# A different first place in the ring of expert rows, for the first tile and for the sample

## The chip, the cores and the metric

The program runs on one core of a Trainium2 chip, and the metric is the device time of one execution in microseconds. The engines of the core work side by side and meet at semaphores: TensorE (PE, with its weight loads PEld), VectorE (DVE), ScalarE (ACT), GpSimd (POOL) and SyncE (SP). Transfers run on 16 DMA engines, and POOL issues the gathers that this text is about.

## The reference, cut to what matters

One step of a hybrid decoder layer is computed for 1024 prompt tokens and 32 sample tokens: projection, a state-space group and an attention group, an output projection, and then the expert mixer, in which each token picks 16 of 16384 experts for each of 8 heads.

```
s1, i1 = lax.top_k(s[:, :, 0], PEER_TOPK)
s2, i2 = lax.top_k(s[:, :, 1], PEER_TOPK)
...
idx = jnp.take_along_axis(cidx, pos, axis=-1)
g = jax.nn.softmax(sc, axis=-1)
u = expert_u[idx]
act = jax.nn.gelu(jnp.einsum('thkd,td->thk', u, xt), approximate=False)
vv = expert_v[idx]
return jnp.einsum('thk,thkd->td', (g * act), vv)
```

So for every token 128 rows `u` and 128 rows `v` of 1024 floats are fetched by index. That fetching, and what is done with the rows, is the mixer stage.

## The kernel before, in words

The stage `experts` treats the prompt as eight tiles of 128 tokens (tiles 0 to 7) and the sample as tile 8 (`LAST`). POOL issues one gather, a **call**, for every 128 rows: 128 calls for each of the tiles 0 to 7, and 32 for the sample, numbered through as `c` (`FIRST_CALL[1]` is 128, `FIRST_CALL[4]` is 512, `FIRST_CALL[8]` is 1024). Two calls are a **pair**, and PE uses a pair in one go.

- Tiles 0 to 3 and the sample are **full** tiles. A call brings `u` and `v` of 128 experts, 128 x 2048 floats (1.05 MB), into one place of `ring`, which has room for 8 (`RING`). DVE forms the dot products with the tokens (L3038), ACT turns them into the small matrices `diag` (L2965 to L2974), and PE multiplies the `v` half into `acc` (L3112, for the sample L3106) and counts the pair in `v_used`.
- Tiles 4 to 7 fetch from a second table, `expert_vh`, which PE has computed densely during tiles 1 to 3 (the matmuls of L2176, stored by SP from `ex_wo`). Their calls bring 1184 to 1280 floats a row into the same memory, cut into 12 smaller places.
- At a change of tile, PE copies the new tile's tokens into rows (L2505, for the sample L2492), DVE and ACT take them (L2520, L2528), `out_vector` and `out_scalar` read the old tile's sums out of `acc` (L2559, L2567) after DVE has done the new tile's second call and ACT its first pair, and only then does PE seed `acc` for the new tile (L3092, for the sample L3087).
- During tile 0 only seven of the eight places carry calls. The eighth, `spare`, holds `mixed[0]` and `mT`, in which the later tiles' tokens are prepared beside tile 0 (`ahead_tensor` and its companions). SP parks the results in memory; `m_parked`, `mT_parked` and `m_turned` say when `spare` is done with.

POOL's calls are one queue, written in the order of `c`. Which place a call takes is decided by `place_of`, and `freed_by` finds the last earlier call whose place overlaps it; before a call POOL waits until PE has used the pair of that call. A call that waits holds up every call behind it, whatever place those have.

Of the kernel before, what the change touches and what calls it, by code (L numbers as in the profile page):

```python
# [15 lines left out]
D = 1024  # L16
# [1603 lines left out]
def experts(nc, t):  # L1620
# [4 lines left out]
    RING = 8  # L1625
# [8 lines left out]
    LAST = NT - 1  # L1634
    FULL = 4
    TILE_CALLS = [SLOTS] * LAST + [QUADS]
    FIRST_CALL = [sum(TILE_CALLS[:k]) for k in range(TILES + 1)]
# [9 lines left out]
    def is_full(k):  # L1647
        return k < FULL or k == LAST

    def tile_of(c):  # L1650
        return next(k for k in range(TILES) if c < FIRST_CALL[k + 1])

    def place_of(c):

        k = tile_of(c)
        i = c - FIRST_CALL[k]
        if k == 0:
            slot, size = i % (RING - 1), 2 * D
        elif k < FULL or k == LAST:
            slot, size = (c - FIRST_CALL[1 if k < FULL else LAST]) % RING, 2 * D  # L1660
        else:
            slot, size = (c - FIRST_CALL[FULL]) % SMALL_RING, SMALL
        return slot + (0 if is_full(k) else RING), slot * size, size

    def row_of(k, j):

        at = k - FULL
        if at < 2:
            return at * P + j * SUB, V_AT + D
        return V_AT, V_AT + D + (at - 2) * P + (j + 1) * SUB  # L1670

    PLACES = [place_of(c) for c in range(FIRST_CALL[TILES])]
    USES = [sum(1 for b in range(c + 1) if PLACES[b][0] == PLACES[c][0]) for c in range(FIRST_CALL[TILES])]

    def freed_by(c):

        at, end = PLACES[c][1], PLACES[c][1] + PLACES[c][2]
        over = [b for b in range(max(0, c - 64), c) if PLACES[b][1] < end and at < PLACES[b][1] + PLACES[b][2]]
        return max(over) if over else None
    with ExitStack() as ctx:  # L1680
# [105 lines left out]

        came = [st.pool_sem(f"came{k}") for k in range(RING + SMALL_RING)]
        ring_flat = ring[:].rearrange("p r d -> p (r d)")
        spare = ring_flat[:, (RING - 1) * 2 * D:RING * 2 * D]
        mixed = [spare[:, 0:D], m[:]]  # L1790
        mT = spare[:, D:2 * D].rearrange("p (c q) -> p c q", q=P)
        mT4 = wo_flat[:, 0:KT * 4 * P].rearrange("p (c q) -> p c q", q=4 * P)
# [654 lines left out]
        def fold_out(eng, c):  # L2447

            if c in (1, 3):
                eng.wait_ge(fold_taken[1], c // 2 + 1)  # L2450
            else:
                eng.wait_ge(fold_taken[0], c // 2 + 1 if c < 4 else c - 1)
# [386 lines left out]
        with nc.Block() as block:  # L2839
# [58 lines left out]
            @block.gpsimd  # L2898
            def _(pool):
                pool.iota(iota_i, pattern=[[1, TOPK]], base=0, channel_multiplier=0).then_inc(iota_up, 1)  # L2900
                fold_out(pool, 2 * PH - 1)
                for k in range(TILES):
                    if k < LAST:
                        pool.wait_ge(idx_ready, GRP * GRP * k)
                    else:
                        pool.wait_ge(few_idx, 1)
                    for i in range(TILE_CALLS[k]):
                        c = FIRST_CALL[k] + i
                        if k == 0 and i % QUADS == 0:
                            pool.wait_ge(idx0, GRP * GRP * (i // QUADS + 1))  # L2910
                        if c == FIRST_CALL[1] + RING - 1:
                            pool.wait_ge(m_parked, 16 * (FULL - 1))
                            pool.wait_ge(mT_parked, 16 * (LAST - 2))
                            pool.wait_ge(m_turned, LAST)
                        if c == FIRST_CALL[FULL]:
                            for n in range(2):
                                pool.wait_ge(h_out[n], 16 * BLOCKS // 2)
                        if freed_by(c) is not None:
                            pool.wait_ge(v_used, freed_by(c) // PAIR + 1)
                        slot, at, _ = PLACES[c]  # L2920
                        index = bass.IndirectOffsetOnAxis((idx_cur[k % 2] if k < LAST else idx_few)[:, i:i + 1], 0)
                        if is_full(k):
                            pool.indirect_dma_start(ring_flat[:, at:at + 2 * D], None, t["expert_uv"], index).then_inc(  # L2923
                                came[slot], 16)
                        else:
                            first, end = row_of(k, i % GRP)
                            pool.indirect_dma_start(ring_flat[:, at:at + end - first], None, t["expert_vh"], index,  # L2927
                                                    element_offset=first).then_inc(came[slot], 16)
# [220 lines left out]
def program(nc, t):  # L3149
    with ExitStack() as ctx:  # L3150
        held = Stage(nc, ctx, "md")
        mid = {"qT": held.sb("qT", [P, HD, SEQ]), "kT": held.sb("kT", [P, HD, SEQ]), "few_T": held.sb("few_T", [P, 2, P])}
        project(nc, t, mid)
        attend(nc, t, mid)
    experts(nc, t)
# [83 lines left out]
```

## Time and profile before

| what | value |
|---|---|
| median of 3 runs | 3404.69 us (3402.88 to 3407.35) |
| the profiled execution's own time | 3401.94 us |
| its span in the trace | 3399.8 us |
| mean granted TensorE clock | 0.902 of full speed |
| PE, DVE, ACT, POOL busy | 84%, 50%, 26%, 35% |
| DMA, mean over the span | 357 GB/s |

The mixer stage begins its calls at 831 us and lasts to the end. The shares are means over stages that have different limits, so the table says which engines are much used, and not which of them is waited for at a given place.

### The profile page before, as it was taken

How to read it: one execution, taken by the hardware profiler on the slowest of the kernel's cores; microseconds unless marked ns; L12 is line 12 of the kernel's file. 1: busy time of each engine (PE TensorE's matmuls, PEld its weight loads, DVE VectorE, ACT ScalarE, POOL GpSimd, SP SyncE). 2: the span in 40 equal slices, each digit the busy share in tenths (PEclk: the TensorE clock that was granted, in tenths of full speed). 3: DMA queues.
4: the chain of work that ended last, by engine and by line, in shares of the span. 5: the costliest groups of instructions: out<-in, count | busy, mean ns of one | idle time of the engine just before them, and what ended most of it. 6: DMA issues, size and time to landing. Idle time of an engine off the chain costs nothing. (4 is left out here: it accounts for less than half of the span.)

```text
span 3399.8 us, 35716 instructions
## 1 busy us (share of the span) xinstructions
PE 2851.9 (84%) x11604; PEld 1080.6 (32%) x11604; DVE 1710.2 (50%) x4812; ACT 872.1 (26%) x2506; POOL 1191.9 (35%) x1243
## 2 busy tenths in 40 slices
PE   8999967869667739999999999999966776757985
PEld 3456533335222203333333333333311110102322
DVE  4335335544768735664356643575346372732335
ACT  2222214423343422223222332223200000012214
POOL 0000003310233324333233332333356666754552
PEclk9999987989878759999999999999998796958997
DMA  3399739965899989999999999999999999999997
GB/s 107 105 335 346 253 98 326 346 218 205 326 360 387 412 367 421 418 412 422 391 404 414 412 418 385 407 409 416 422 400 418 417 416 412 415 410 353 417 364 319
DMA packets 294500, 1214.07 MB, mean 357 GB/s; under 512 B 33893, under 2 KB 73530, under 8 KB 224338
## 3 DMA queue, kind: packets, MB, share of 16 engines
q0 software_dynamic: 165008, 917.14, 66.6%
q1 hardware_dynamic: 124010, 286.33, 23.4%
q10 hardware_dynamic: 5296, 8.32, 0.7%
q8 instruction: 92, 1.51, 0.2%
q14 instruction: 94, 0.77, 0.1%
HBM read 1150.20 MB, written 133.10 MB: 377 GB/s over the span
## 5 line engine op out<-in xcount | busy, mean ns | idle before, releaser
L2923 POOL DMA_INDIRECT ex_ring<-in_expert_uv,ex_idx_cur x512 | 566.6, 1107 | 1163.0 <-PE ex_acc L3112 984.9
L3038 DVE CUSTOM_DVE_ANT_0 ex_ring<-ex_ring,ex_rows 128x1024 f32<-128x1024 f32 x544 | 664.6, 1223 | 615.4 <-DMA ex_ring<-in_expert_uv,ex_idx_cur 575.5
L2176 PE MATMUL ex_pt<-ex_wo 128*128 128x512 f32 x2048 | 919.1, 597 | 2.5 <-DMA ex_wo<-in_uT 2.5
L3112 PE MATMUL ex_acc<-ex_ring,ex_diag 128*32 128x512 f32 x4096 | 632.6, 698 | 268.9 <-DVE ex_diag L3045 178.7
L2927 POOL DMA_INDIRECT ex_ring<-mid_expert_vh,ex_idx_cur x512 | 489.6, 956 | 308.6 <-PE ex_acc L3112 196.9
L2176 PEld LDWEIGHTS ex_pt<-ex_wo 128*128 128x128 f32 x2048 | 381.5, 190 | 526.0 <-issue 521.3
L3045 DVE SCALAR_TENSOR_TENSOR ex_diag<-ex_ring,ex_gate_cur,ex_pick_row 128x32 f32<-128x32 f32 x512 | 127.5, 252 | 445.5 <-DMA ex_ring<-mid_expert_vh,ex_idx_cur 367.5
L3112 PEld LDWEIGHTS ex_acc<-ex_ring,ex_diag 128*32 128x32 f32 x4096 | 88.0, 115 | 736.6 <-DVE ex_diag L3045 396.4
L2194 ACT ACTIVATE ex_wo<-ex_pt 128x512 f32<-128x512 f32 x128 | 76.4, 597 | 732.0 <-PE ex_pt L2176 551.3
L349 PE MATMUL pj_bank<-pj_aT,pj_wbuf 128*128 128x512 f32 x512 | 227.1, 598 | 5.1 <-DVE pj_aT L546 5.1
L2965 ACT ACTIVATE ex_act_out<-ex_dots 128x2 f32<-128x2 f32 x272 | 54.3, 200 | 406.7 <-DVE ex_dots L3038 406.1
L2974 ACT ACTIVATE ex_diag<-ex_pick_row,ex_coef 128x32 f32<-128x32 f32 x544 | 145.4, 314 | 25.6 <-ACT ex_coef L2968 0.7
L2090 PE MATMUL ex_pk<-ex_w,ex_wo 128*128 128x512 f32 x256 | 144.7, 647 | 0.0
L1848 PE MATMUL ex_pt<-ex_wo,ex_aT 128*128 128x512 f32 x256 | 124.9, 640 | 18.0 <-DMA ex_wo<-in_w_out 9.0
L349 PEld LDWEIGHTS pj_bank<-pj_aT,pj_wbuf 128*128 128x128 f32 x512 | 96.4, 192 | 122.5 <-issue 117.9
L2637 PE MATMUL ex_pk<-ex_w,ex_aT 128*128 128x512 f32 x256 | 123.9, 627 | 11.1 <-issue 11.1
L2968 ACT ACTIVATE ex_coef<-ex_act_out,ex_gate_cur 128x1 f32<-128x1 f32 x512 | 122.9, 287 | 8.3
L353 PE MATMUL pj_bank<-pj_wbuf,pj_aT 128*128 128x512 f32 x256 | 112.9, 595 | 0.0
L1848 PEld LDWEIGHTS ex_pt<-ex_wo,ex_aT 128*128 128x128 f32 x256 | 50.4, 204 | 96.8 <-issue 79.6
L2116 ACT ACTIVATE ex_gate_f<-ex_best,ex_neg 128x16 f32<-128x16 f32 x56 | 16.5, 296 | 251.0 <-DVE ex_neg L2137 250.9
L1452 ACT ACTIVATE at_s<-at_s,at_mn 128x128 f32<-128x128 f32 (+7 forms) x64 | 49.1, 768 | 104.1 <-DVE at_mn L1351 99.0
L2637 PEld LDWEIGHTS ex_pk<-ex_w,ex_aT 128*128 128x128 f32 x256 | 47.6, 197 | 87.9 <-issue 87.9
(450 smaller groups left out, 2766.1 us busy)
## 6 DMA issues: line engine op xcount, KB each, us to landing
mid_expert_vh<-in_expert_uv SPq DMA_DIRECT2D x32, 2048.0 KB
ex_wo<-in_uT SPq DMA_DIRECT2D x128, 512.0 KB, 9.0
mid_expert_vh<-ex_wo SPq DMA_DIRECT2D x128, 256.0 KB, 13.4
at_ring<-in_cache_kT SPq DMA_DIRECT2D x64, 256.0 KB, 8.4
at_ring<-in_cache_kT POOLq DMA_DIRECT2D x64, 256.0 KB, 6.4
at_ring<-in_cache_v SPq DMA_DIRECT2D x64, 256.0 KB, 7.6
at_ring<-in_cache_v POOLq DMA_DIRECT2D x64, 256.0 KB, 6.0
pj_wbuf<-in_w_in SPq DMA_DIRECT2D x6, 2048.0 KB, 19.1
```

The costliest lines, as they stand in the source:

```text
L349: mm = pe.matmul(out[:], w[:, k, i * P:(i + 1) * P], aT[:, k, half * 512:(half + 1) * 512], start=(k == 0), stop=(k == KT - 1))
L1848: mm = pe.matmul(pt[n][:], aT[:, c, :], wo[:, c, n * 512:(n + 1) * 512], start=(c == 0), stop=(c == KT - 1))
L2090: mm = pe.matmul(pk[n][:].rearrange("p j n -> p (j n)"), tokens_T, w2[:, c, n * 512:(n + 1) * 512], start=(c == 0), stop=(c == KT - 1))
L2176: mm = pe.matmul(pt[b % 2][:], block_buf[b % 3][:, c, :], mT4[:, c, :], start=(c == 0), stop=(c == KT - 1))
L2637: mm = pe.matmul(pk[half][0:n].rearrange("p j n -> p (j n)"), aT[:, c, 0:n], wg[:, c, half * 512:(half + 1) * 512], start=(c == 0), stop=( ...
L2923: pool.indirect_dma_start(ring_flat[:, at:at + 2 * D], None, t["expert_uv"], index).then_inc(came[slot], 16)
L2927: pool.indirect_dma_start(ring_flat[:, at:at + end - first], None, t["expert_vh"], index, element_offset=first).then_inc(came[slot], 16)
L2968: act.activation(coef[:, half, p:p + 1], act_out[:, half, p:p + 1], ACT.Copy, scale=(gate_cur[k % 2] if k < LAST else gate_few)[:, i + p:i ...
L2974: ins = act.activation(diag[:, q % HALVES, p, :], pick_row[:], ACT.Copy, scale=coef[:, half, p:p + 1])
L3038: dve.tensor_tensor_reduce(out=u, in0=u, in1=rows[:, j, :], scale=1.0, scalar=0.0, op0=ALU.mult, op1=ALU.add, accum_out=dots[:, f % HALVES ...
L3045: ins = dve.scalar_tensor_tensor(out=diag[:, q % HALVES, c % PAIR, :], in0=h_row(c), scalar=gate_cur[k % 2][:, i:i + 1], in1=pick_row[:], ...
L3112: mm = pe.matmul(acc[n][quarter(j), :], diag[:, q % HALVES, p, :], value_row(c)[:, n * 512:(n + 1) * 512], start=False, stop=last <= 2, ti ...
```

## The change

In the first tile the place that is kept free for `spare` is now the first (place 0) and no longer the last (place 7). Tile 0's calls run through places 1 to 7, and the run is offset so that its last seven calls take the places 1, 2, ..., 7 in this order. Call 128, tile 1's first, takes place 0, and it now has in front of it the three waits on `spare` that stood in front of call 135. The sample's calls are offset in the same way: its first takes place 5, not place 0.

```
         if k == 0:
-            slot, size = i % (RING - 1), 2 * D
-        elif k < FULL or k == LAST:
-            slot, size = (c - FIRST_CALL[1 if k < FULL else LAST]) % RING, 2 * D
+            slot, size = 1 + (i + RING - 3) % (RING - 1), 2 * D
+        elif k < FULL:
+            slot, size = (c - FIRST_CALL[1]) % RING, 2 * D
+        elif k == LAST:
+            slot, size = (i + RING - 3) % RING, 2 * D
         else:
...
-        spare = ring_flat[:, (RING - 1) * 2 * D:RING * 2 * D]
+        spare = ring_flat[:, 0:2 * D]
...
-                        if c == FIRST_CALL[1] + RING - 1:
+                        if c == FIRST_CALL[1]:
                             pool.wait_ge(m_parked, 16 * (FULL - 1))
```

The order of the instructions on every engine stays as it was. What moves is the wait in front of a call. These are POOL's rows before, from the last quarter of tile 0 to the end of tile 1. A semaphore is printed under the name that its number had in an earlier stage: `pj_silu_done` is `v_used`, `pj_convolved` is `idx_ready` (the new tile's indices), and `pj_grown`, `pj_gt_ready`, `pj_less` are the three waits on `spare`; `ex_idx_cur0` and `ex_idx_cur1` are the two buffers of indices, for the even and for the odd tiles.

```order
L2923 DMA ex_ring<-in_expert_uv,ex_idx_cur0 128x2048 [waits pj_silu_done] x31
L2923 DMA ex_ring<-in_expert_uv,ex_idx_cur1 128x2048 [waits pj_silu_done,pj_convolved]
L2923 DMA ex_ring<-in_expert_uv,ex_idx_cur1 128x2048 [waits pj_silu_done] x6
L2923 DMA ex_ring<-in_expert_uv,ex_idx_cur1 128x2048 [waits pj_grown,pj_gt_ready,pj_less]
L2923 DMA ex_ring<-in_expert_uv,ex_idx_cur1 128x2048 [waits pj_silu_done] x120
```

And these are the same rows of the changed kernel with the first two of tile 2 behind them; its line numbers are higher by two.

```order
L2925 DMA ex_ring<-in_expert_uv,ex_idx_cur0 128x2048 [waits pj_silu_done] x31
L2925 DMA ex_ring<-in_expert_uv,ex_idx_cur1 128x2048 [waits pj_gt_ready,pj_grown,pj_less,pj_convolved]
L2925 DMA ex_ring<-in_expert_uv,ex_idx_cur1 128x2048 [waits pj_silu_done] x127
L2925 DMA ex_ring<-in_expert_uv,ex_idx_cur0 128x2048 [waits pj_silu_done,pj_convolved]
L2925 DMA ex_ring<-in_expert_uv,ex_idx_cur0 128x2048 [waits pj_silu_done] x127
```

Call 128 has lost its wait on `v_used` and has the three waits on `spare` in its place; call 135 has a wait on `v_used` like its neighbours. At the sample nothing shows in such rows, since each call waits on `v_used` in both kernels; what differs is the count it waits for, which follows from `place_of` and `freed_by`. Worked out from these two functions, with the place that a call takes and the pair that must be done first:

| call | 128 | 129 | 130 | 131 | 132 | 133 | 134 | 135 |
|---|---|---|---|---|---|---|---|---|
| before: place | 0 | 1 | 2 | 3 | 4 | 5 | 6 | 7 |
| before: pair | 63 | 63 | 60 | 61 | 61 | 62 | 62 | `spare` |
| changed: place | 0 | 1 | 2 | 3 | 4 | 5 | 6 | 7 |
| changed: pair | `spare` | 60 | 61 | 61 | 62 | 62 | 63 | 63 |

| call | 1024 | 1025 | 1026 | 1027 | 1028 | 1029 | 1030 | 1031 |
|---|---|---|---|---|---|---|---|---|
| before: place | 0 | 1 | 2 | 3 | 4 | 5 | 6 | 7 |
| before: pair | 508 | 509 | 510 | 511 | 511 | 506 | 507 | 507 |
| changed: place | 5 | 6 | 7 | 0 | 1 | 2 | 3 | 4 |
| changed: pair | 506 | 507 | 507 | 508 | 509 | 510 | 511 | 511 |

Pair 63 is the last of tile 0, and pair 511 the last of tile 7. Tiles 1 to 3 and tiles 4 to 7 use the places as before, and so does the change from tile 3 to tile 4.

## Rows read from the trace of the kernel before

**Rows 1.** The page: all DMA packets of the span.
```profile
DMA packets 294500, 1214.07 MB, mean 357 GB/s; under 512 B 33893, under 2 KB 73530, under 8 KB 224338
```

**Rows 2.** Windows: tile 0, tile 1, tiles 4 to 7, sample.
```profile
core 0: us, PE busy (x) PEld busy (x) DVE busy (x) ACT busy (x) POOL busy (x), PEclk, DMA share, GB/s
831.00:1236.00 405.00, 270.76 (x1038) 95.70 (x1038) 285.27 (x805) 148.82 (x482) 136.91 (x128) 0.79 0.95 377
...
1268.00:1656.00 388.00, 385.19 (x1237) 142.54 (x1234) 208.67 (x513) 107.61 (x378) 137.65 (x120) 1.00 1.02 416
...
2488.00:3289.00 801.00, 593.77 (x2649) 136.06 (x2642) 350.47 (x1440) 81.10 (x190) 489.56 (x512) 0.82 1.01 405
3289.00:3399.80 110.80, 63.08 (x446) 24.78 (x444) 52.43 (x89) 47.19 (x120) 36.92 (x32) 0.70 0.77 314
```

**Rows 3.** Timeline of POOL, calls 127, 128, 135: start, duration, [idle before, releaser].
```profile
1235.47 0.93 POOL L2923 DMA_INDIRECT ex_ring<-in_expert_uv,ex_idx_cur  x1 [4.56 <-PE ex_acc L3112]
1251.45 0.94 POOL L2923 DMA_INDIRECT ex_ring<-in_expert_uv,ex_idx_cur  x1 [15.05 <-PE ex_acc L3112]
...
1260.90 0.93 POOL L2923 DMA_INDIRECT ex_ring<-in_expert_uv,ex_idx_cur  x1 [0.30 <-issue]
```

**Rows 4.** Windows at the change from tile 0 to tile 1 (columns as in Rows 2).
```profile
1236.00:1246.00 10.00, 4.77 (x24) 1.00 (x28) 6.42 (x11) 3.40 (x12) 0.40 (x1) 0.50 0.69 287
1246.00:1252.00 6.00, 4.63 (x36) 0.94 (x28) 2.05 (x4) 2.41 (x7) 0.55 (x1) 0.88 0.00 0
```

**Rows 5.** Timeline at the same place: SP, PE, DVE.
```profile
1203.17 0.38 SPq L2863 DMA_DIRECT2D ex_wo<-mid_park_mT  x1
...
1233.23 1.93 PE L3112 MATMUL ex_acc<-ex_ring,ex_diag 128*32 128x512 f32 x8 [4.79 <-ACT ex_diag L2974]
...
1249.60 1.03 PE L3112 MATMUL ex_acc<-ex_ring,ex_diag 128*32 128x512 f32 x8
...
1249.85 0.69 DVE L2520 COPY ex_rows<-ex_pk 128x512 f32<-128x512 f32 x1 [1.03 <-PE ex_pk L2505]
...
1257.31 1.22 DVE L3038 CUSTOM_DVE_ANT_0 ex_ring<-ex_ring,ex_rows 128x1024 f32<-128x1024 f32 x1 [6.77 <-DMA ex_ring<-in_expert_uv,ex_idx_cur]
...
1259.76 1.22 DVE L3038 CUSTOM_DVE_ANT_0 ex_ring<-ex_ring,ex_rows 128x1024 f32<-128x1024 f32 x1 [1.22 <-DMA ex_ring<-in_expert_uv,ex_idx_cur]
...
1262.96 3.98 PE L3092 MATMUL ex_acc<-ex_h,ex_ident 128*128 128x512 f32 x6 [12.33 <-ACT ex_work L2567]
```

**Rows 6.** Timeline of PE: the seeding of the tile after.
```profile
1684.60 2.13 PE L3092 MATMUL ex_acc<-ex_h,ex_ident 128*128 128x512 f32 x6 [1.18 <-ACT ex_work L2567]
```

**Rows 7.** Timeline of POOL: call 512 of tile 4.
```profile
2488.57 1.01 POOL L2927 DMA_INDIRECT ex_ring<-mid_expert_vh,ex_idx_cur  x1 [7.35 <-DMA mid_expert_vh<-ex_wo]
```

**Rows 8.** Timeline of POOL: calls 1023, 1024 and 1025.
```profile
3278.40 0.93 POOL L2927 DMA_INDIRECT ex_ring<-mid_expert_vh,ex_idx_cur  x1 [0.30 <-issue]
3289.36 0.94 POOL L2923 DMA_INDIRECT ex_ring<-in_expert_uv,ex_idx_few  x1 [10.02 <-PE ex_acc L3112]
3295.32 1.86 POOL L2923 DMA_INDIRECT ex_ring<-in_expert_uv,ex_idx_few  x1 [5.02 <-PE ex_acc L3112]
```

**Rows 9.** Timeline from tile 7 to the sample: PE and DVE.
```profile
3282.84 1.07 PE L3112 MATMUL ex_acc<-ex_ring,ex_diag 128*32 128x512 f32 x8
...
3293.95 2.78 PE L3112 MATMUL ex_acc<-ex_ring,ex_diag 128*32 128x512 f32 x24
...
3295.14 1.22 DVE L3038 CUSTOM_DVE_ANT_0 ex_ring<-ex_ring,ex_rows 128x1024 f32<-128x1024 f32 x1 [0.37 <-DMA ex_ring<-in_expert_uv,ex_idx_few]
...
3301.80 1.23 DVE L3038 CUSTOM_DVE_ANT_0 ex_ring<-ex_ring,ex_rows 128x1024 f32<-128x1024 f32 x1 [5.42 <-DMA ex_ring<-in_expert_uv,ex_idx_few]
...
3306.28 1.08 PE L3087 MATMUL ex_acc<-ex_h,ex_ident 32*32 32x256 f32 x8 [9.55 <-ACT ex_wo L2567]
```

**Rows 10.** Windows in the sample (columns as in Rows 2).
```profile
3312.00:3328.00 16.00, 8.10 (x60) 3.36 (x56) 8.96 (x15) 10.57 (x24) 6.21 (x7) 0.61 1.02 424
...
3341.00:3360.00 19.00, 19.00 (x105) 7.66 (x108) 9.72 (x16) 7.57 (x21) 10.24 (x8) 1.00 1.01 422
```

## The prediction

> **What bounds the kernel now.** I read the page first, then windows over the tiles of the mixer, and then the timelines of the engines at the two changes of tile that the edit reaches. The page says only that 1214.07 MB moved at a mean of 357 GB/s [rows 1]. The windows say what that mean hides [rows 2]. In tile 1, PE is busy 385.19 of 388 us at the full clock: PE sets the pace there, with the transfers close behind (416 GB/s). Over tiles 4 to 7, PE is busy 593.77 of 801 us and the DMA engines are occupied throughout (share 1.01): the gathers set the pace. In a quiet stretch of the sample it is the gathers again, at 424 GB/s [rows 10]; a call of 128 x 2048 floats is 1.049 MB, so one call takes 1.049 / 424 = 2.47 us of the transfers' time there.
>
> None of these paces is changed by the edit. What it touches is the joints. At the joint from tile 0 to tile 1, POOL issues call 127 at 1235.47 and call 128 not before 1251.45, after 15.05 us idle; then the whole ring follows without a wait, up to call 135 at 1260.90 [rows 3]. Call 128 waited for pair 63, the last of tile 0, which PE ran at 1249.60 for 1.03 us [rows 5]. Six of the calls behind it waited for nothing of their own. Meanwhile the transfers ran dry: share 0.69 from 1236 to 1246, and 0.00 with 0 GB/s from 1246 to 1252 [rows 4]. DVE's first dot product of tile 1 starts at 1257.31, ended by a DMA wait, the second at 1259.76, and PE seeds the new sums at 1262.96 after 12.33 us idle [rows 5]. At the joint from tile 7 to the sample the same happens in small: call 1024 at 3289.36 after 10.02 us idle, call 1025 at 3295.32 after another 5.02 us [rows 8], the second dot product at 3301.80 after waiting 5.42 us for its data, and PE seeding at 3306.28 after 9.55 us idle [rows 9].
>
> **The change, part by part.**
>
> *First joint.* Call 128 takes the place that carried no call, and need not wait for PE. It can follow call 127 at 1235.47 + 0.93 + 0.30 = 1236.7 [rows 3]. Call 129 waits for pair 60; that ran at 1233.23 for 1.93 us [rows 5], so it is done at 1235.2 and call 129 goes out at 1237.9. Calls 130 to 135 then follow pairs 61 to 63 as these finish. When do 128 and 129 land? A share of 0.69 of the ten microseconds from 1236 [rows 4] is 6.9 us of work, so what was in flight ended near 1243; two more calls at 2.47 us are there at 1245.4 and 1247.9. DVE can't use them so soon: it takes the last of tile 1's token rows at 1249.85 for 0.69 us [rows 5]. So the first dot product starts at 1250.54, bounded by DVE and no longer by a transfer, with some 5 us of cover for call 128. The second starts 1.2 us later, one duration of the same row, at 1251.75. Before, seeding began 1262.96 - 1259.76 = 3.20 us after the start of the second dot product; the instructions between are the same, so it begins at 1254.95, and **8.0 us** are gained. Lower bound: if the second product comes 2.45 us after the first as it did before (1259.76 - 1257.31), 6.8 us. Upper bound: PE's idle time shrinks from 12.33 us to some 4, and where PE had idled only 1.18 us, seeding took 2.13 us and not 3.98 [rows 5, 6]; if the clock is still up, 1.85 us come on top, 9.9 us. I take no such bonus, since 4 us is nearer to an idle engine than 1.18.
>
> For the landing of a gather issued into empty queues the trace has 1257.31 - 1251.45 = 5.86 us [rows 3, 5] and, at the sample, 3295.14 - 3289.36 = 5.78 us at most [rows 8, 9]. The Trainium skill, "DMA: Bandwidth & Descriptors", section "Anatomy of one DMA — SWDGE (gpsimd) path", gives about 2.0 us and the bytes at 436 GB/s, by estimate 4.4 us for a call. By that, a drained ring would cost 1.5 us less than the rows say, and the sum below would be 13.5 us and not 15.0. The rows decide.
>
> Does the gain last? PE leaves tile 1's start 8.0 us earlier and paces tiles 1 to 3; call 512 waits for the last store of PE's dense results [rows 7], which moves along; and tiles 4 to 7 are as long as their gathers. No transfer of fixed time stands between.
>
> *The moved waits.* The three waits on `spare` now stand in front of call 128, and all of tile 1's calls queue behind them. SP issued the reload of the parked tokens at 1203.17 [rows 5], behind a wait on the last of the parked stores in its own queue, and that store follows the last turn and ACT's and DVE's copies of it. So the waits are met 33 us before 1236.7: they cost nothing. With that cover gone they would cost one for one.
>
> *Second joint.* Call 1024 now waits for pair 506 and calls 1025 and 1026 for pair 507, which PE finished at 3282.84 + 1.07 = 3283.9 [rows 9]; all three are issued by about 3287, into transfers that had only tile 7's last calls to carry, the last of which POOL issued at 3278.40 [rows 8]. Call 1027 has the wait that 1024 had (3289.36), 1028 that of 1025 (3295.32), and so on: from there each call goes out when the call three numbers lower went out before. Three calls are 3 x 2.47 = 7.4 us of the transfers' time. The first two products can start at 3295.14 and 1.2 us later, and PE still has to finish pair 511, at 3293.95 + 2.78 = 3296.7 [rows 9]. With the 3306.28 - 3301.80 = 4.48 us from second product to seeding, PE seeds at 3300.8, 5.5 us earlier. So 5.5 us if PE's start is what counts, 7.4 us if the stream of calls is. The stream runs at its full rate for most of the sample; only from 3341 to 3360 is PE busy for all of 19 us [rows 10], and there the transfers are still at 422 GB/s. I take **7.0 us**, near the stream.
>
> The places of tiles 1 to 7 and the number of instructions stay as they are: nothing.
>
> *Sum.* 8.0 + 7.0 = 15.0 us off the profiled execution's own 3401.94 us, 3386.9 us. The median of the runs is 2.75 us above that execution (3404.69), so I expect 3389.7 us. The bounds give gains of 6.8 + 5.5 = 12.3 to 9.9 + 7.4 = 17.3 us, 3387.4 to 3392.4; runs before lay from 1.8 below their median to 2.7 above it, so the likeliest case's own range is 3385 to 3395.
>
> **The rivals.**
>
> *One joint pays, the other doesn't.* The weaker is the sample. If PE's matmuls for tile 7's end (the 19 us at 100%) start no earlier, because what they wait for on ACT and DVE is late for another reason, the stream is held there and the early calls only wait longer in the ring. Or the other way: tile 1 begins earlier, but is held up by transfers that already run at 416 GB/s against the 424 of the quiet stretch. For it: both resources are nearly full in both places. Against it: these engines do their work in a fixed order behind the dot products, so it moves with them. Then about 7.0 to 8.0 us remain: 3396.7 to 3397.7.
>
> *Nothing is gained.* The same 1214.07 MB have to be moved, and if memory allowed no more over the whole than the 357 GB/s of the page, bytes left out of one gap would be missing in another: 3404.7 us. Against it, 416 GB/s over 388 us and 424 over 16 [rows 2, 10], well above the mean. The Trainium skill states such a limit, about 358 GB/s of memory bandwidth for a core ("DMA: Bandwidth & Descriptors", section "Specifications"); the mean fits it to a hair, the stretches do not.
>
> *Slower.* The moved waits are met later than I read them: the row at 1203.17 shows SP past the parked stores, but not POOL past its waits. Now that they stand ahead of call 128, all of tile 1's ring would starve, where before seven calls were already out. The place is call 128; it decides from an issue at 1251.45 on (14.8 us late), the first joint then being a loss. At 1251.45 + 7.0 = 1258.5 the second joint's gain is used up. Held until 1270, for example, the first joint would lose 18.6 us, the sample return 7.0, and the time be 3416.3 us. It needs an error of 67 us in what I read from one row.
>
> **How the numbers follow.** Both joints pay: 0.77, and its time, 3389.7, is my forecast. One joint only: 0.14. Nothing: 0.05. Slower: 0.04. The second case begins at 3396.7; with the range up to 3396 about 0.02 of it is inside, and of the first some 0.02 to 0.04 fall out by scatter, so that 3385 to 3396 holds a little under 8 in 10. A change of 0.2% is 6.8 us, about what three runs of this kernel can tell from none. One joint alone, at 7.0 to 8.0 us, stands just beyond that, so I count 0.09 of its 0.14 as faster and 0.05 as the same. Faster: 0.77 + 0.09 = 0.86; same: 0.05 + 0.05 = 0.10; slower: 0.04.
>
> **What the changed profile would show.** Call 128 follows call 127 on POOL by about 1.2 us, with no wait on PE; the six microseconds of 0 GB/s are gone; DVE's first product of tile 1 stands directly behind the row copies; PE idles about 4 us before seeding and not 12.33; call 512 is issued 8 us earlier than 2488.57. At the sample three calls are out before 3289 less those 8 us, and the dot products from the fourth on stand about 7 us nearer to tile 7's end. The forecast is wrong if call 128 waits on `spare`, if the first products still wait for their data, if tiles 1 to 3 grow by what the joint gave, or if the sample's stretch at full PE starts where it did, relative to tile 7.

## The result, and the profile after

The changed kernel takes 3383.0 us in the median of 8 runs (3378.45 to 3395.31); the kernel before, run 8 times, 3403.9 us. The ratio is 0.9943, with a 95% interval of 0.9928 to 0.9958, so 14 to 25 us were gained. The forecast was 15.0 us and 3389.7; its direction and both its mechanisms are borne out below, but the median lies 2.0 us under the range.

First the places that the prediction spoke of. These are POOL's calls 127 to 130 of the changed kernel and then call 134, the first that waits for pair 63 (start, duration, idle before and what ended it); line numbers are higher by two than in the kernel before.

```profile
1229.69 0.94 POOL L2925 DMA_INDIRECT ex_ring<-in_expert_uv,ex_idx_cur  x1 [8.07 <-PE ex_acc L3114]
1230.93 0.94 POOL L2925 DMA_INDIRECT ex_ring<-in_expert_uv,ex_idx_cur  x1 [0.30 <-issue]
1232.18 1.88 POOL L2925 DMA_INDIRECT ex_ring<-in_expert_uv,ex_idx_cur  x1 [0.30 <-issue]
1236.92 0.94 POOL L2925 DMA_INDIRECT ex_ring<-in_expert_uv,ex_idx_cur  x1 [2.86 <-PE ex_acc L3114]
...
1247.10 1.54 POOL L2925 DMA_INDIRECT ex_ring<-in_expert_uv,ex_idx_cur  x1 [3.04 <-PE ex_acc L3114]
```

Call 128 follows call 127 by 1.24 us with no wait on PE, where it had waited 15.05 us [rows 3]; call 129 follows without a wait too, since pair 60 is done by then, and call 130 comes as pair 61 is done. The windows over the same joint show what the transfers did.

```profile
core 0: us, PE busy (x) PEld busy (x) DVE busy (x) ACT busy (x) POOL busy (x), PEclk, DMA share, GB/s
1230.00:1240.00 10.00, 2.28 (x12) 0.40 (x16) 5.60 (x9) 2.83 (x12) 5.32 (x5) 0.50 1.02 422
1240.00:1246.00 6.00, 6.00 (x44) 1.49 (x40) 2.63 (x5) 2.27 (x8) 1.87 (x2) 0.73 1.01 416
1246.00:1251.00 5.00, 0.84 (x9) 0.05 (x1) 4.92 (x8) 2.29 (x7) 2.47 (x2) 0.91 1.02 424
```

The 0.69 and then 0.00 of [rows 4] have become 1.02, 1.01 and 1.02: the ring no longer runs dry. Next the timeline of DVE and PE at this joint, from PE's last pair of tile 0 to its first of tile 1.

```profile
1245.75 1.03 PE L3114 MATMUL ex_acc<-ex_ring,ex_diag 128*32 128x512 f32 x8
...
1246.01 0.69 DVE L2522 COPY ex_rows<-ex_pk 128x512 f32<-128x512 f32 x1 [1.02 <-PE ex_pk L2507]
1246.61 1.21 DVE L3040 CUSTOM_DVE_ANT_0 ex_ring<-ex_ring,ex_rows 128x1024 f32<-128x1024 f32 x1
...
1247.75 1.22 DVE L3040 CUSTOM_DVE_ANT_0 ex_ring<-ex_ring,ex_rows 128x1024 f32<-128x1024 f32 x1
...
1250.95 3.98 PE L3094 MATMUL ex_acc<-ex_h,ex_ident 128*128 128x512 f32 x6 [4.16 <-ACT ex_work L2569]
...
1254.86 1.94 PE L3114 MATMUL ex_acc<-ex_ring,ex_diag 128*32 128x512 f32 x8
```

The first product, DVE's dot product at 1246.61, starts at the end of the row copy and waits for no transfer. PE idles 4.16 us before seeding, not 12.33 [rows 5]. From the start of the last pair to seeding it is 1250.95 - 1245.75 = 5.20 us, where it was 1262.96 - 1249.60 = 13.36 [rows 5]: **8.16 us less**.

At the second joint, POOL's calls 1024 to 1027 and PE and DVE beside them:

```profile
3265.99 0.94 POOL L2925 DMA_INDIRECT ex_ring<-in_expert_uv,ex_idx_few  x1 [1.64 <-PE ex_acc L3114]
...
3270.10 0.94 POOL L2925 DMA_INDIRECT ex_ring<-in_expert_uv,ex_idx_few  x1 [3.17 <-PE ex_acc L3114]
...
3271.34 0.94 POOL L2925 DMA_INDIRECT ex_ring<-in_expert_uv,ex_idx_few  x1 [0.30 <-issue]
...
3274.72 0.94 POOL L2925 DMA_INDIRECT ex_ring<-in_expert_uv,ex_idx_few  x1 [2.44 <-PE ex_acc L3114]
...
3279.83 2.78 PE L3114 MATMUL ex_acc<-ex_ring,ex_diag 128*32 128x512 f32 x24
...
3286.41 0.63 PE L3089 MATMUL ex_acc<-ex_h,ex_ident 32*32 32x256 f32 x8 [3.80 <-ACT ex_wo L2569]
...
3287.42 1.23 DVE L3040 CUSTOM_DVE_ANT_0 ex_ring<-ex_ring,ex_rows 128x1024 f32<-128x1024 f32 x1 [0.43 <-DMA ex_ring<-in_expert_uv,ex_idx_few]
...
3356.97 1.23 DVE L3040 CUSTOM_DVE_ANT_0 ex_ring<-ex_ring,ex_rows 128x1024 f32<-128x1024 f32 x1 [1.20 <-DMA ex_ring<-in_expert_uv,ex_idx_few]
```

Three calls are out before the fourth takes the wait that call 1024 had. Measured from PE's last three pairs of tile 7 (the row x24), seeding comes after 6.58 us where it was 12.33 [rows 9], the fifth product (3287.42) after 7.59 us, where the second stood at 7.85, and the last product of the sample after 77.14 us. Before, that last product stood at 3379.84 and so 85.89 us behind: **8.75 us less**.

```profile
3379.84 1.23 DVE L3038 CUSTOM_DVE_ANT_0 ex_ring<-ex_ring,ex_rows 128x1024 f32<-128x1024 f32 x1 [1.20 <-DMA ex_ring<-in_expert_uv,ex_idx_few]
```

These two do not make up the 23.4 us by which the spans of the two profiled executions differ (3399.8 and 3376.4). The first call of the mixer is already 7.13 us earlier, although nothing ahead of it was edited. It stands here first before and then after the change, with call 512 after the change behind it:

```profile
831.13 1.00 POOL L2923 DMA_INDIRECT ex_ring<-in_expert_uv,ex_idx_cur  x1 [79.44 <-ACT ex_w L2937]
```

```profile
824.00 1.00 POOL L2925 DMA_INDIRECT ex_ring<-in_expert_uv,ex_idx_cur  x1 [78.96 <-ACT ex_w L2939]
...
2474.56 1.00 POOL L2929 DMA_INDIRECT ex_ring<-mid_expert_vh,ex_idx_cur  x1 [6.33 <-DMA mid_expert_vh<-ex_wo]
```

Stage by stage, after against before: up to the first call -7.13 us; tile 0 up to its last pair +3.28; the first joint -8.16; from seeding to call 512 (2488.57 in [rows 7]) -2.00; tiles 4 to 7 -0.11; from PE's last pairs of tile 7 to the last product -8.75; the rest -0.53. That is -23.40. Whether the first, second and fourth of these belong to the change or to the execution was the question for the experiments.

### The profile page after: what moved, and what is told of

Read it like the earlier page. It is cut to its first block and busy times, and to the rows that moved or that the text cites. A ratio compares the mean times of both kernels' runs of the same rounds, so it can differ in the third digit from the quotient of the medians.

```text
span 3376.4 us, 35716 instructions
## 1 busy us (share of the span) xinstructions
PE 2860.0 (85%) x11604; PEld 1080.3 (32%) x11604; DVE 1709.1 (51%) x4812; ACT 871.2 (26%) x2506; POOL 1190.8 (35%) x1243
## 3 DMA queue, kind: packets, MB, share of 16 engines
q1 hardware_dynamic: 124010, 286.33, 23.4%
## 5 line engine op out<-in xcount | busy, mean ns | idle before, releaser
L2092 PEld LDWEIGHTS ex_pk<-ex_w,ex_wo 128*128 128x128 f32 x256 | 38.7, 191 | 110.6 <-issue 110.6
```

Source lines behind the costliest of these rows:

```text
L2092: mm = pe.matmul(pk[n][:].rearrange("p j n -> p (j n)"), tokens_T, w2[:, c, n * 512:(n + 1) * 512], start=(c == 0), stop=(c == KT - 1))
```

## The experiments

Two theories stood against each other for what the joints leave over: that it is scatter of the unedited stages (J), or that the edit makes these faster too, by where code or data come to lie (U).

**The kernel before, once more**, with no edit.

> The kernel before, unchanged, as a control. In the two profiles at hand the first call of the mixer is issued at 831.1 us before and at 824.0 us after, though nothing ahead of it was edited. Theory J (the gain is made at the two joints alone, what lies ahead of the mixer scatters from execution to execution): a ratio of 1.000 within some 0.003, and a first call anywhere between 822 and 833 us. Rival U (the edit also makes the unedited stages faster, by where code or data come to lie): the first call within 1 us of 831 again.

**The changed kernel, once more**, with no edit.

> The changed kernel, unchanged, as a control. Theory J: the joints again 8.2 us (from the start of PE's last pair of tile 0 to the start of seeding: 5.2 us, not 13.4) and 8.7 us (from PE's last three pairs of tile 7 to the last dot product of the sample: 77.1 us, not 85.9), so 17 to 19 us and a ratio near 0.995, with a first call anywhere between 822 and 833 us. Rival U: a first call within 1 us of 824 again, and a ratio near 0.993.

The repeat of the kernel before took 3402.51 us in the median of 12 runs, ratio 1.0001 [0.9987, 1.0015], and its runs lay between 3392.83 and 3419.26 us. The repeat of the changed kernel took 3386.09 us in the median of 6, against 3401.76 us for the kernel before beside it; ratio 0.9941 [0.9924, 0.9959]. The first call of the mixer in the two traces, the kernel before and then the changed one:

```profile
826.95 1.00 POOL L2923 DMA_INDIRECT ex_ring<-in_expert_uv,ex_idx_cur  x1 [78.53 <-ACT ex_w L2937]
```

```profile
834.88 1.00 POOL L2925 DMA_INDIRECT ex_ring<-in_expert_uv,ex_idx_cur  x1 [79.06 <-ACT ex_w L2939]
```

Now the changed kernel is the late one, by 7.9 us, beyond the 833 us that I had allowed. U falls for this stretch. At the first joint almost nothing scatters: in the changed kernel's repeat, PE's last pair of tile 0 and its seeding are

```profile
1257.08 1.03 PE L3114 MATMUL ex_acc<-ex_ring,ex_diag 128*32 128x512 f32 x8
1262.28 3.98 PE L3094 MATMUL ex_acc<-ex_h,ex_ident 128*128 128x512 f32 x6 [4.16 <-ACT ex_work L2569]
```

and 5.20 us apart again, to the hundredth; the sample needs 77.26 us. The kernel before has 13.64 us at the first joint in its repeat, where it had 13.36, and 84.82 us in the sample, where it had 85.89:

```profile
1247.84 1.03 PE L3112 MATMUL ex_acc<-ex_ring,ex_diag 128*32 128x512 f32 x8
1261.48 3.98 PE L3092 MATMUL ex_acc<-ex_h,ex_ident 128*128 128x512 f32 x6 [12.62 <-ACT ex_work L2567]
...
3289.52 2.78 PE L3112 MATMUL ex_acc<-ex_ring,ex_diag 128*32 128x512 f32 x24
...
3374.34 1.23 DVE L3038 CUSTOM_DVE_ANT_0 ex_ring<-ex_ring,ex_rows 128x1024 f32<-128x1024 f32 x1 [1.21 <-DMA ex_ring<-in_expert_uv,ex_idx_few]
```

**The first joint alone.** The edit is against the changed kernel.

```
         elif k == LAST:
-            slot, size = (i + RING - 3) % RING, 2 * D
+            slot, size = i % RING, 2 * D
```

> Tile 0 leaves the first place free as in the change; the sample's calls take the places as before. Theory J: seeding begins 5.2 us after the start of tile 0's last pair (13.4 before), the sample needs 85.9 us from PE's last three pairs of tile 7 to its last dot product as before, and 8 to 10 us are gained (ratio 0.9970 to 0.9977). Rival U: 12 us or more, with the first call near 824 us. Rival X (the two joints are not independent, the second pays only when the first is earlier or the reverse): less than 5 us or more than 13.

3392.92 us in the median of 12 runs, ratio 0.9974 [0.9958, 0.9989]. The first joint is 5.19 us. At the second, seeding and the last product follow PE's last pairs of tile 7 by 12.25 and 84.75 us, as in the kernel before (12.33 and 85.89 us in its first trace, 12.27 and 84.82 in its repeat):

```profile
3283.97 2.78 PE L3114 MATMUL ex_acc<-ex_ring,ex_diag 128*32 128x512 f32 x24
3296.22 1.08 PE L3089 MATMUL ex_acc<-ex_h,ex_ident 32*32 32x256 f32 x8 [9.46 <-ACT ex_wo L2569]
```

```profile
3368.72 1.23 DVE L3040 CUSTOM_DVE_ANT_0 ex_ring<-ex_ring,ex_rows 128x1024 f32<-128x1024 f32 x1 [1.22 <-DMA ex_ring<-in_expert_uv,ex_idx_few]
```

**The sample alone.** Tile 0, `spare` and the wait are those of the kernel before; only the sample's line of `place_of` is the changed one.

```
-        elif k < FULL or k == LAST:
-            slot, size = (c - FIRST_CALL[1 if k < FULL else LAST]) % RING, 2 * D
+        elif k < FULL:
+            slot, size = (c - FIRST_CALL[1]) % RING, 2 * D
+        elif k == LAST:
+            slot, size = (i + RING - 3) % RING, 2 * D
```

> Only the sample's calls are offset; tile 0 and its free place are as before. Theory J with the stream of gathers counting: 7.5 us of the stream and about 1.2 us from two smaller stalls that fall away, so 8.7 us (ratio 0.9974), and 77 us from PE's last three pairs of tile 7 to the last dot product. Rival S (PE's seeding counts, as half of the prediction's term had it): 5.5 us (ratio 0.9984) and 80 us. At the first joint, seeding begins 13.4 us after the start of tile 0's last pair, as before.

3395.26 us in the median of 12, ratio 0.9973 [0.9962, 0.9985]. The first joint is the old one, 13.49 us (the first two rows). From PE's last pairs of tile 7 the seeding is at 6.58 us and the last product, which started at 3367.26, at 77.23 us:

```profile
1249.21 1.03 PE L3114 MATMUL ex_acc<-ex_ring,ex_diag 128*32 128x512 f32 x8
1262.70 3.98 PE L3094 MATMUL ex_acc<-ex_h,ex_ident 128*128 128x512 f32 x6 [12.46 <-ACT ex_work L2569]
...
3290.03 2.78 PE L3114 MATMUL ex_acc<-ex_ring,ex_diag 128*32 128x512 f32 x24
3296.61 0.63 PE L3089 MATMUL ex_acc<-ex_h,ex_ident 32*32 32x256 f32 x8 [3.80 <-ACT ex_wo L2569]
```

By the ratios the two halves give 0.26% and 0.27% by themselves and 0.57% to 0.59% together. The intervals of these times are too wide to rule out rival X alone; the traces do it, since either joint is the new one beside the old other: the two are independent.

**The order of the places without the free place in front.** In tile 0 the last place stays free, and only the run is offset (shown against the kernel before); the sample is that of the change.

```
         if k == 0:
-            slot, size = i % (RING - 1), 2 * D
+            slot, size = (i + RING - 3) % (RING - 1), 2 * D
```

> The sample as in the change; in tile 0 the last place stays free as before, and only the run of the calls is offset, so that its last seven take places 0 to 6 in this order. Call 128 then waits for pair 60 and not for the free place, 129 and 130 for pair 61, 131 and 132 for pair 62, 133 and 134 for pair 63, 135 for the free place. Theory J with DVE's row copies deciding when the first product starts: what counts is that places are taken in the order in which they were filled, so seeding begins 5.2 to 6 us after the start of tile 0's last pair, and the time is that of the change within its scatter (ratio near 0.995). Rival F (the free place in front is what pays, by the one call that it lets out ahead): about one call later, 2.5 us, so 7.5 to 8 us to seeding.

3389.71 us in the median of 6, ratio 0.9962 [0.9947, 0.9977], which overlaps the interval of the change. Seeding is again 5.20 us behind the start of tile 0's last pair, although call 129 is issued later here (after pair 61, not 60). DVE's first product again starts behind the row copies, with no wait:

```profile
1252.13 1.03 PE L3114 MATMUL ex_acc<-ex_ring,ex_diag 128*32 128x512 f32 x8
...
1252.99 1.22 DVE L3040 CUSTOM_DVE_ANT_0 ex_ring<-ex_ring,ex_rows 128x1024 f32<-128x1024 f32 x1
...
1257.33 3.98 PE L3094 MATMUL ex_acc<-ex_h,ex_ident 128*128 128x512 f32 x6 [4.17 <-ACT ex_work L2569]
```

So rival F falls: what pays is that the places are taken in the order in which they were filled. That the free one comes first adds nothing here, since DVE's row copies start the first product in both.

**One call ahead at the sample, not three.** The edit is against the changed kernel.

```
         elif k == LAST:
-            slot, size = (i + RING - 3) % RING, 2 * D
+            slot, size = (i + RING - 1) % RING, 2 * D
```

> Tile 0 as in the change; the sample's first call takes place 7 and then 0, 1, 2, ..., so that one call goes out ahead and not three. From PE's last three pairs of tile 7 to the last dot product of the sample: the stream of gathers (one call of 2.5 us) says 82.5 us, where three calls ahead gave 77.2 and none 84.8 to 85.9. Rival S (PE's seeding counts, and one call ahead already brings the second product early): about 79 to 80 us.

From PE's last pairs of tile 7 to the last product 3364.37 - 3281.48 = 82.89 us, with seeding at 6.59 us all the same:

```profile
3281.48 2.78 PE L3114 MATMUL ex_acc<-ex_ring,ex_diag 128*32 128x512 f32 x24
3288.07 0.63 PE L3089 MATMUL ex_acc<-ex_h,ex_ident 32*32 32x256 f32 x8 [3.80 <-ACT ex_wo L2569]
```

```profile
3364.37 1.23 DVE L3040 CUSTOM_DVE_ANT_0 ex_ring<-ex_ring,ex_rows 128x1024 f32<-128x1024 f32 x1 [1.19 <-DMA ex_ring<-in_expert_uv,ex_idx_few]
```

PE starts as early as with three calls ahead, and the sample still takes 5.6 us longer (82.89 against the 77.14 to 77.38 us of four traces with three ahead): rival S falls, the stream of gathers counts. That is 2.8 us for each of the two calls, of which a part is a pause of about 1 us before the twenty-fourth product that those four traces don't have: the twelfth product starts 30.79 us behind PE's last pairs here and 25.45 to 26.17 us there, 2.3 to 2.7 us a call. The time is 3386.51 us in the median of 5, the ratio 0.9956 [0.9942, 0.9971]; by the time alone this kernel can't be told from the change.

**The old sums first.** On top of the change (the edit is against the changed kernel), DVE and ACT read tile 0's sums ahead of tile 1's first products.

```
+                    if k == 1:
+                        out_scalar(act, 0)
                     for q in range(FIRST_PAIR[k], end):
...
-                        if k and q == FIRST_PAIR[k]:
+                        if k > 1 and q == FIRST_PAIR[k]:
                             out_scalar(act, k - 1)
...
+                    if k == 1:
+                        out_vector(dve, 0)
                     for i in range(n):
...
-                        if i == 1 and k:
+                        if i == 1 and k > 1:
                             out_vector(dve, k - 1)
```

> The change, and at the first joint DVE and ACT read tile 0's sums out of the accumulators ahead of tile 1's first products and not behind them. If seeding is now bounded by the products that stand ahead of that read-out on DVE and ACT, it begins 2.6 to 3 us after the start of tile 0's last pair, not 5.2, and PE's first pair of tile 1 comes 2 to 3 us earlier (9.1 us after the start of the last pair of tile 0 in the changed kernel); if the clock stays up over the shorter pause, seeding takes about 2.1 us and not 4.0. Rival: the products or the clock hold PE all the same, and the first pair of tile 1 stays at 9.1 us. Either way the whole time moves by less than its scatter, 2 to 3 us, ratio 0.994.

PE at the first joint, from the last pair of tile 0 to the first of tile 1 and the first dense matmuls:

```profile
1248.24 1.03 PE L3118 MATMUL ex_acc<-ex_ring,ex_diag 128*32 128x512 f32 x8
1250.84 2.10 PE L3098 MATMUL ex_acc<-ex_h,ex_ident 128*128 128x512 f32 x6 [1.57 <-ACT ex_work L2569]
1254.58 1.07 PE L3118 MATMUL ex_acc<-ex_ring,ex_diag 128*32 128x512 f32 x8 [1.63 <-ACT ex_diag L2978]
1255.58 5.42 PE L2178 MATMUL ex_pt<-ex_wo 128*128 128x512 f32 x12
```

Seeding begins after 2.60 us, the first pair of tile 1 after 6.34 us, 2.77 us earlier than the 9.11 of the changed kernel, and the dense matmuls after 7.34 us where they stood at 1256.73, so 10.98 us, 3.64 us earlier. That is a gain at this place; in the whole time, 3386.81 us in the median of 5 and a ratio of 0.9953 [0.9938, 0.9967], it can't be told from the change. From tile 0's last pair to call 512 this trace takes 1230.9 us, and the five others with the new first joint 1226.1 to 1233.2: whether the 3.64 us last until there doesn't show.

At the second joint this kernel does what the change does, with three calls ahead, and yet its last product comes later than in the other four traces, 78.78 us behind PE's last pairs of tile 7 and not 77.14 to 77.38:

```profile
3285.76 2.78 PE L3118 MATMUL ex_acc<-ex_ring,ex_diag 128*32 128x512 f32 x24
3292.34 1.08 PE L3093 MATMUL ex_acc<-ex_h,ex_ident 32*32 32x256 f32 x8 [3.80 <-ACT ex_wo L2569]
...
3364.54 1.23 DVE L3044 CUSTOM_DVE_ANT_0 ex_ring<-ex_ring,ex_rows 128x1024 f32<-128x1024 f32 x1 [1.19 <-DMA ex_ring<-in_expert_uv,ex_idx_few]
```

## Why the prediction was right and wrong

**The first joint** was sized at 8.0 us and measured 8.16 in the first pair of traces; over all traces (that of the old sums first aside) it is 13.36 to 13.64 us without the change and 5.19 to 5.20 with it, so 8.3. The step that bounded the first product by the row copies and not by the landing is shown by the timeline after and by the run with only the order changed. The bonus of a clock still up was rightly not taken, though it was close: the granted clock was still 1.00 from 1249 to 1250 us and 0.50 from 1250.4 on, seeding began at 1250.95 and took 3.98 us, as before.

**The moved waits** cost nothing, as forecast: call 128 shows no wait beyond POOL's own 0.30 us.

**The second joint** is the term of the sum that was mis-sized. Between PE's start (5.5 us) and the stream (7.4 us) I took 7.0. The traces give 84.75 to 85.89 us without and, in four of five, 77.14 to 77.38 us with three calls ahead, 7.9 us between these means; with the fifth, the 78.78 us of the old sums first, it is 7.6. The run with one call ahead shows that PE's start does not set the sample's length, and so should not have drawn the term below the stream. What lies over 7.4 comes, in the first pair of traces, from pauses further on: there the gain is 7.5 us from the sixth product to the twelfth, 8.16 from the thirteenth and 8.75 from the twenty-third. Why these pauses differ between executions I did not try to find.

**The gain lasted** through tiles 1 to 7: from tile 0's last pair to call 512 the three traces with the old first joint take 1234.8 to 1239.0 us, the five with the new one (that of the old sums first aside) 1226.1 to 1233.2, and from call 512 to PE's last pairs of tile 7 all nine take 804.0 to 806.6. Neither "one joint only" nor "nothing is gained" nor "slower" came true. Memory could do more than the mean of 357 GB/s: 422, 416 and 424 GB/s stand where 0.69 and 0.00 of the engines had been used. The Trainium skill states a limit of about 358 GB/s for a core in "DMA: Bandwidth & Descriptors", section "Specifications"; these three stretches lie above it.

**What failed is the range**, and in it the step "runs before lay from 1.8 below their median to 2.7 above it". Three runs gave a scatter of 4.5 us, and the twelve runs of the repeat spread over 26 us. Two smaller errors lay on the same side. The joints give 8.3 + 7.9 = 16.2 us, 1.2 more than forecast. And the start of the sum, the 3404.69 us of three runs, was high: all sixty runs of the kernel before that these series hold have a median of 3402.8. Less 16.2 that is 3386.6 us, inside the range. The changed kernel's second series is 3386.09, its first 3383.0; so that the median fell under the range, and not into it, is, as far as these runs tell, the luck of the first series (20.9 us between its medians, 3401.76 - 3386.09 = 15.7 us in the second). All ratios of kernels with both joints changed, 0.9941 to 0.9962, agree with 16 us (0.9952) in their intervals.

The spread sits in the stages that I had counted as fixed. In eight traces (all but that of the old sums first) the first call of the mixer is issued between 824.00 and 834.88 us, the stretch from seeding to call 512 takes 1220.9 to 1228.0 us, and tile 0 up to its last pair 418.5 to 422.2. The stretch from seeding to call 512 does not go with the edit: 1221.3 to 1225.6 us with the old first joint, 1220.9 to 1228.0 with the new one. Tile 0 may go with it a little: 418.5, 420.9 and 421.7 us with its calls in the old order, 421.7 to 422.2 in the five traces with the new one, 1.6 us between the means. Three traces don't settle it, and what makes these stages scatter stays open; it was not tried.

## What to carry to other kernels

Where buffers are handed from one phase to the next, let the new phase take them in the order in which the old one filled them: an in-order queue is held by its first wait, however many free places stand behind it. For each call ahead at such a joint a transfer-bound phase saves about one transfer (7.6 to 7.9 us for three here), while a phase whose first step waits for something else saves only up to that step. And before a range is made from a few runs, compare unedited stages in two traces of the same kernel: here one of them moved by 10.9 us, more than either joint was worth, while the first joint repeated to 0.3 us and the second to 1.6.

## What the runs showed of the hardware

Whether PE's granted clock outlives a short pause is not decided by the length of the pause alone. These are windows over seeding (columns as in [rows 2]). The first two are at the first joint: the changed kernel, after 4.16 us of idling, and the kernel with the old sums first, after 1.57 us.

```profile
1250.95:1254.90 3.95, 3.95 (x10) 0.84 (x12) 2.48 (x5) 1.22 (x5) 0.00 (x0) 0.50 1.03 426
```

```profile
1250.84:1252.94 2.10, 2.10 (x6) 0.47 (x6) 2.10 (x3) 0.00 (x0) 1.96 (x1) 1.00 1.03 429
```

The same six matmuls took 3.98 us at 0.50 of the full clock (1.2 GHz) and 2.10 us at 1.00 (2.4 GHz); before, after 12.33 us of idling, they took 3.98 us too. The next two are at the second joint, of the same two kernels, and there PE had idled for 3.80 us in both.

```profile
3286.41:3286.98 0.57, 0.57 (x9) 0.16 (x9) 0.57 (x2) 0.00 (x0) 0.25 (x1) 1.00 1.04 417
```

```profile
3292.34:3293.35 1.01, 1.00 (x8) 0.20 (x8) 0.62 (x3) 0.35 (x2) 0.25 (x1) 0.50 1.05 406
```

After the same pause the eight seeding matmuls took 0.63 us at the full clock in one and 1.08 us at half of it in the other; four more traces with a pause of 3.80 us have 0.63. So the change left the clock of seeding at the first joint as it was and, in five of the six traces with calls ahead, raised it at the second, where it had been 1.08 us after 9.55 us of idling. What decides between two pauses of one length these runs do not show.
